# Who asks for the pages of values: SyncE's one list, or ScalarE between its own steps

## The chip, the cores and the metric

The kernel runs on one core of one Trainium2 chip. The metric is the device time of one execution in microseconds (us): the median of three runs is 1784.17 us. PE is the matrix engine, PEld its weight loads, DVE the vector engine, ACT the scalar engine (ScalarE), POOL the GpSimd engine and SP the sync engine, which here does nothing but ask for transfers.

## The reference

One inference step of a decoder with two layers, for a prompt of 512 tokens and for 8 sample sequences of 4 new tokens each. Each sequence has 2048 tokens behind it, whose keys and values lie in a paged cache: 16 pages of 128 tokens per sequence, named by a page table. What a layer computes, cut to its core:

```python
xn = rms_norm(h, attn_norm_w)
q_h, k_h, i_h, log_f, g_h, q_d, k_d, v_d = project(xn, w_in, lb, pos)
o_h, s_fin = hgrn2_recurrence(q_h, k_h, i_h, log_f, s0)        # gated linear recurrence, 4 heads
# differential attention, 4 heads, two softmax maps each; for the samples:
k_past = cache_k[l][page_table]; v_past = cache_v[l][page_table]
p = softmax(concat(q @ k_past, q @ k_new)); a = p[:, :, 0] - lam * p[:, :, 1]
o_d = a @ concat(v_past, v_new)
o = concat(rms_norm(o_h) * sigmoid(g_h), rms_norm(o_d) * (1 - lam_init))
h = h + o @ w_o
h = h + hier_moe(rms_norm(h, ffn_norm_w), ...)                  # top-2 of 4 experts in the top group of 4
```

A page of keys or of values is 128 tokens x 4 heads x 128 numbers in f32, so 256 KB.

## The kernel before

The program is written engine by engine: each engine has its own list of steps, with semaphores between them, and runs it in order. Both layers run the same program. A layer goes through the input projection (PE at L712), the prompt's attention together with the projection of the gates (PE L758, copied out by ACT at L1346 and L1348), then the stage that this change is about, here called the page stage, then the output projection (L1009) and the experts (L1058, L1082).

**The page stage** reads 128 pages of keys and 128 pages of values per layer. They are asked for four at a time: a *quad* is four pages of one sequence, 1.049 MB, each page by an issue of its own, after one read of four page numbers out of the page table into registers (TENSOR_LOAD, L613). There are 32 quads of keys, K0 to K31, and 32 of values, V0 to V31. On PE, DVE, ACT and POOL the stage is a loop over 146 numbered slots; a table says which step each engine takes in a slot. The tables:

- `SCORES` holds the slots in which PE multiplies the queries with the keys of one sequence (L816, 128 matmuls, one sequence of 4 quads at a time). Before it, DVE turns the key pages on the spot (L1651, two pages at a time).
- `SUM_UP` holds two slots: after four sequences and after eight, DVE takes maxima (L1675), ACT the exponentials (L1382), PE turns the probabilities (L838, five groups), and ACT copies each group from PSUM (L1388 four times, L1390).
- `VALUES` holds the slots in which PE multiplies probabilities with one quad of values (L859, 32 matmuls): V0 to V15 between slots 45 and 95, V16 to V31 at 107, 109, and so on to 137.
- Between these stand the items of the recurrence (HGRN): its levels (PE L966, L969, L972; DVE; POOL L2039), its keys (PE L889, ACT L1282), its state (PE L898), its four groups of rows. For a group of rows PE multiplies (L910, L912), ACT squares (L1287), DVE sums (L1609), ACT takes roots (L1294), DVE divides (L1613, L1616), and PE turns the result back (L921). After it come the samples' recurrent states, which POOL loads from memory (L2075), for PE at L987.

**Where pages land.** Keys go through a ring of four units of two quads (in `wslots`). Values go to seven homes (L451, `V_HOME`): home 0 lies in the tile that the trace names `heads`, homes 1 to 6 in `wslots`. V0 to V15 use homes 0, 1 and 2 in turn; V16 to V31 use homes 3 to 6 too, which are key units that are no longer needed.

**Who asks.** SP asks for all 64 quads of a layer, in one list that is fixed when the program is built (`page_order`, L479), and each quad waits until its home is free. For keys that is when the scores that read the unit before are done (`sq_ps`). V0 waits for the prompt's attention and its stored values, V1 and V2 for the scores of the third sequence, and every later quad of values until PE has used the quad that lay in the same home (`pv_ps`), or, for the first use of homes 3 to 6, for the scores of the seventh or the last sequence. A quad in this list that waits holds up all that stand behind it.

Of the kernel before, what the change touches and what calls it, by code (L numbers as in the profile page):

```python
# [21 lines left out]
L, D, S, DB, DT = 2, 1024, 512, 8, 4  # L22
# [7 lines left out]
NT = PT + 1  # L30
# [146 lines left out]
def build(nc, t_in, t_out):  # L177
# [4 lines left out]
    with ctx:  # L182
# [38 lines left out]
        vquad = [a.rearrange("p (j h n) -> p j h n", j=4, h=H) for a in (t_a[:, 4096:6144], w_a[:, 0:2048], w_a[:, 2048:4096])]  # L221
        NV = len(vquad)
# [77 lines left out]
        def small(name, shape, dt=F32):  # L300
# [5 lines left out]
        ptab = small("page_ids", (DB * NPG,), I32)  # L306
# [90 lines left out]
        first, par = sem("constants_then_final_w_loaded"), sem("params_loaded")  # L397
# [10 lines left out]
        st_v = sem("v_stored")  # L408
        fp_ps, fp_ok = sem("feat_proj_psum"), sem("feat_proj_ready")
        pa_qk, pa_max, pa_exp, pa_comb, pa_at, pa_ate, pa_pv, pa_od = (  # L410
            sem(x) for x in ("p_scores", "p_max", "p_exp", "p_mixed", "p_t_psum", "p_t_ready", "p_o_psum", "p_o_ready"))
# [41 lines left out]
        NPAR = 13  # L453
# [6 lines left out]
        def item(s):  # L460

            return ITEM_AT.get(s, (None, 0, 0))

        def unit_pages(w):

            n = w // 2
            in_order = UNIT_SLOT[2 * n] < UNIT_SLOT[2 * n + 1]
            return n, 8 * (w % 2 if in_order else 1 - w % 2)

        loads = {}  # L470
# [34 lines left out]
        def vn(l, v):  # L505

            return 17 * (GROUPS * l + v // 16) + v % 16 + 2
# [41 lines left out]
        def _(sp):  # L549
            with nc.allow_non_contiguous_dma(reason="small parameter columns"):  # L550
# [53 lines left out]
                for l in range(L):  # L604
                    for j in range(4 if l == 0 else 0, 7):
                        if l and j == 1:

                            sp.wait_ge(yg_in[NT - 1], 32 * l)
                        load_w(l * per + j)

                    def four_pages(g):

                        return nc.values_load_multi_w_load_instructions(  # L613
                            ptab[0:1, 4 * g:4 * g + 4], engines=(mybir.EngineType.SP,), min_val=0, max_val=t_in["cache_k"].shape[1] - 1,
                            skip_runtime_bounds_check_because="the page table names pages of the cache")[1]

                    def load_page(page, dst, cache, done):
                        sp.dma_start(dst, cache[l, bass.ds(page, 1)].rearrange("o p h n -> (o p) (h n)")).then_inc(done, 16)  # L618

                    for kind, q in page_order():  # L620
                        c, _count = loads[(l, kind, q)]
                        if kind == 0:
                            w = q // 2
                            if UNIT_AFTER[w] is None:
                                sp.wait_ge(*last_use(("in", l, 6 if w == 5 else 3 + w)))
                            else:
                                sp.wait_ge(sq_ps, DB * l + UNIT_AFTER[w] + 1)
                            n, first_page = unit_pages(w)
                            ids = four_pages((NPG * n + first_page) // 4 + q % 2)
                            for j in range(4):  # L630
                                load_page(ids[j], kring[:, UNIT_SLOT[w], 4 * (q % 2) + j, :], t_in["cache_k"], quad_loaded[c])
                        else:
                            if q == 0:
                                sp.wait_ge(pa_pv, 16 * (l + 1))
                                sp.wait_ge(st_v, 16 * NT * (l + 1))
                            elif q < NV:
                                sp.wait_ge(sq_ps, DB * l + 3)
                            else:
                                before = [v for v in range(q) if V_HOME[v] == V_HOME[q]]
                                if before:  # L640
                                    sp.wait_ge(pv_ps, vn(l, before[-1]))
                                else:
                                    sp.wait_ge(sq_ps, DB * l + (7 if V_HOME[q] < 5 else 8))
                            ids = four_pages(q)
                            for j in range(4):
                                load_page(ids[j], vquad[V_HOME[q]][:, j].rearrange("p h n -> p (h n)"), t_in["cache_v"], quad_loaded[c])
                    sp.wait_ge(sq_ps, DB * (l + 1))
                    sp.wait_ge(pv_ps, vn(l, max(v for v in range(NQ) if V_HOME[v] in (3, 4))))
                    load_w(l * per + 7)
                    sp.wait_ge(pv_ps, vn(l, max(v for v in range(NQ) if V_HOME[v] in (1, 2))))  # L650
                    load_w(l * per + 8)
                    sp.wait_ge(pv_ps, (l + 1) * 17 * GROUPS)
                    for q in range(3 * NE):
                        if q == 6:
                            sp.wait_ge(lg_ps, NT * (l + 1))
                        if q == 2:
                            sp.wait_ge(o_ok, 6 * (l + 1))
                            for b in range(DB - 3, DB):
                                sp.wait_ge(sh_st[b % 3], state_count(l, b))
                        load_w(l * per + 9 + q)  # L660

                    def extra(t):
                        sp.wait_ge(y_ps, 2 * TILES * (l + 1))
                        e = sp.value_load(exi[0:1, 0:MAXX][:, bass.ds(t, 1)], min_val=0, max_val=NE - 1)
                        for slot, what in ((2, "gate"), (3, "up")):
                            sp.dma_start(wslot(slot).rearrange("p (c u n) -> p c (u n)", c=DC // 2, u=2),
                                         t_in["w_" + what][l, bass.ds(e, 1)].rearrange("o (c p u) n -> p (o c) (u n)", p=P, u=2)
                                         ).then_inc(xw[l], 16)
                        sp.dma_start(wslot(4).rearrange("p (c n) -> p c n", c=4),
                                     t_in["w_down"][l, bass.ds(e, 1)].rearrange("o (c p) n -> p (o c) n", p=P)  # L670
                                     ).then_inc(xd[l], 16)
                        sp.wait_ge(xp[l], t * XP["all"] + XP["all"])
                    extra_tiles(sp, l + 1, extra)
# [552 lines left out]
        def _(act):  # L1226
# [65 lines left out]
            def rows_root(l, n):  # L1292
                act.wait_ge(hsum, PT * l + n + 1)
                A(rt16[:, n, :], ssq16[:, n, :], ACT.Sqrt, bias=con("eps"), scale=1.0 / HD).then_inc(hroot, 1)  # L1294

            act.wait_ge(first, 32)
            for l in range(L):
                norm_roots(2 * l)
# [36 lines left out]
                for g in range(32):  # L1335
# [28 lines left out]
                    if 2 <= v < 18:  # L1364
# [4 lines left out]
                            act.wait_ge(pa_pv, U - 1)  # L1369
                        A(aT[u % 2][:, 0:w], bank[4][:, 0:w], ACT.Copy).then_inc(pa_ate, 1)  # L1370

                for s in range(SLOTS):
                    hgrn(l, item(s - 1))
                    if item(s - 3)[0] == "out":
                        rows_root(l, item(s - 3)[2])
# [788 lines left out]
```

## Time and profile before

| | |
|---|---|
| median of 3 runs | 1784.17 us (1779.02 to 1793.12) |
| profiled execution | 1789.67 us, span 1788.0 us |
| mean granted clock of TensorE in it | 0.923 |
| busy: PE, PEld | 1535.6 us (86%), 826.7 us (46%) |
| busy: DVE, ACT, POOL | 648.4 us (36%), 273.3 us (15%), 159.4 us (9%) |
| transfers by hardware queues | 155650 packets, 377.10 MB |
| page stage, layer 0 | about 250 to 490 us of the span |
| page stage, layer 1 | about 1125 to 1366 us of the span |

Times below are in us from the start of the span. In a timeline a row is a run of like instructions of one engine: start, length, engine, line, operation, output<-input, count, and in brackets how long the engine sat idle ahead of it and what ended that. "SPq" and "ACTq" are the sequencers of SP and ACT, which issue transfers and wait on semaphores. A busy PE is not a PE at its peak, and the share of the 16 transfer engines can read above 1.

### The profile page before, as it was taken

Reading aid. Unit: us, or ns where it says so; the run is one execution under the profiler, and the core shown is the slowest. Engines: PE = TensorE matmul, PEld = TensorE weight load, DVE = VectorE, ACT = ScalarE, POOL = GpSimd, SP = SyncE. Lnnn points to the kernel's source line nnn. Section 1 sums busy time; section 2 is a strip of 40 time slices with the busy share of each in tenths; the row PEclk is TensorE's granted clock in tenths of the full one; section 3 lists DMA queues with packets and bytes.
Section 4 is the critical chain, followed back from the end, with each engine's and each line's share of the span. In section 5 each row is a group of like instructions: output and inputs, shape, how many; then the busy total and the mean of one; then the engine's idle time right before and its main releaser. Section 6 shows DMA issues by size and latency. Waiting matters only on the chain. (4 is left out here: it accounts for less than half of the span.)

```text
span 1788.0 us, 31105 instructions
## 1 busy us (share of the span) xinstructions
PE 1535.6 (86%) x12558; PEld 826.7 (46%) x12558; DVE 648.4 (36%) x1500; ACT 273.3 (15%) x594; POOL 159.4 (9%) x218
## 2 busy tenths in 40 slices
PE   6999996667699999999599999865687989999990
PEld 3457773445345334333244677634453553333330
DVE  2223757774413400000231167668542151000004
ACT  2112331012001011111111233110110100111112
POOL 1010000220200000000200000002111000000003
PEclk9999998788798999999799999977888979999995
DMA  8431138797850799899642121679979029989974
GB/s 249 162 135 48 48 129 291 274 367 259 288 217 27 290 410 411 340 411 411 239 176 78 67 95 48 210 250 350 341 250 349 39 96 390 412 339 412 411 295 174
DMA packets 172356, 437.45 MB, mean 245 GB/s; under 512 B 23922, under 2 KB 23923, under 8 KB 172211
## 3 DMA queue, kind: packets, MB, share of 16 engines
q1 hardware_dynamic: 155650, 377.10, 56.8%
q0 software_dynamic: 16560, 58.34, 8.7%
q8 instruction: 101, 1.65, 0.4%
q14 instruction: 45, 0.36, 0.1%
HBM read 402.75 MB, written 32.64 MB: 244 GB/s over the span
## 5 line engine op out<-in xcount | busy, mean ns | idle before, releaser
L1058 PE MATMUL bank<-wslots,heads 128*32 128x512 f32 (+2 forms) x1088 | 266.2, 593 | 7.5 <-DVE heads L1847 3.8
L758 PE MATMUL bank<-xT,wslots 128*128 128x272 f32 x1024 | 242.4, 393 | 1.5 <-ACT heads L1331 0.8
L758 PEld LDWEIGHTS bank<-xT,wslots 128*128 128x128 f32 x1024 | 191.4, 190 | 42.2 <-issue 4.9
L1058 PE MATMUL bank<-hgrn,heads 128*32 128x512 f32 (+2 forms) x704 | 182.8, 593 | 0.0
L1972 DVE TENSOR_TENSOR temps<-temps,bank 128x512 f32<-128x512 f32 x24 | 16.5, 688 | 449.4 <-PE bank L1058 449.4
L712 PE MATMUL bank<-wslots,xT 128*128 128x512 f32 x384 | 172.9, 604 | 5.8 <-DMA wslots<-in_w_in 4.2
L1651 DVE STREAM_TRANSPOSE wslots<-wslots 128x1024 f32<-128x1024 f32 x128 | 153.5, 1226 | 2.7 <-DMA wslots<-in_cache_k 1.8
L1082 PE MATMUL bank<-wslots,temps 128*32 128x512 f32 (+2 forms) x544 | 141.3, 594 | 1.4 <-ACT temps L1414 1.4
L1058 PEld LDWEIGHTS bank<-wslots,heads 128*32 128x32 f32 (+2 forms) x1088 | 85.6, 127 | 116.9 <-issue 112.2
L1009 PE MATMUL bank<-wslots,xT 128*128 128x512 f32 x256 | 116.0, 614 | 3.8 <-DVE xT L1721 3.8
L712 PEld LDWEIGHTS bank<-wslots,xT 128*128 128x128 f32 x384 | 72.5, 194 | 94.0 <-issue 89.4
L816 PE MATMUL bank<-wslots,smalls 32*32 32x512 f32 x2048 | 89.3, 722 | 25.8 <-DVE wslots L1651 24.5
L1058 PEld LDWEIGHTS bank<-hgrn,heads 128*32 128x32 f32 (+2 forms) x704 | 55.1, 122 | 76.9 <-issue 76.9
L1009 PEld LDWEIGHTS bank<-wslots,xT 128*128 128x128 f32 x256 | 50.0, 198 | 67.2 <-issue 62.9
L859 PE MATMUL bank<-wslots,heads 128*32 128x128 f32 x1472 | 58.5, 304 | 19.6 <-DMA wslots<-in_cache_v 15.4
L816 PEld LDWEIGHTS bank<-wslots,smalls 32*32 32x32 f32 x2048 | 38.5, 113 | 64.8 <-issue 32.3
L1082 PEld LDWEIGHTS bank<-wslots,temps 128*32 128x32 f32 (+2 forms) x544 | 43.6, 129 | 48.3 <-issue 45.8
L2044 POOL DMA_DIRECT2D y_scratch<-heads x24 | 13.7, 572 | 509.7 <-ACT heads L1411 509.7
L2039 POOL TENSOR_TENSOR hgrn<-hgrn 128x256 f32<-128x256 f32 (+1 forms) x56 | 44.3, 792 | 162.8 <-PE bank L975 103.4
L859 PEld LDWEIGHTS bank<-wslots,heads 128*32 128x32 f32 x1472 | 45.4, 123 | 26.3 <-DMA wslots<-in_cache_v 18.3
L1082 PE MATMUL bank<-xT,temps 128*32 128x512 f32 (+1 forms) x192 | 56.6, 594 | 0.0
L1082 PE MATMUL bank<-hgrn,temps 128*32 128x512 f32 (+1 forms) x256 | 56.4, 594 | 0.0
(319 smaller groups left out, 1697.0 us busy)
## 6 DMA issues: line engine op xcount, KB each, us to landing
wslots<-in_cache_k SPq DMA_DIRECT2D x256, 256.0 KB, 4.3
wslots<-in_cache_v SPq DMA_DIRECT2D x184, 256.0 KB, 4.8
wslots<-in_w_gate SPq DMA_DIRECT2D x20, 2048.0 KB, 16.7
wslots<-in_w_down SPq DMA_DIRECT2D x20, 2048.0 KB, 14.8
wslots<-in_w_up SPq DMA_DIRECT2D x18, 2048.0 KB, 15.9
wslots<-in_w_in SPq DMA_DIRECT2D x14, 2048.0 KB, 10.2
hgrn<-in_w_up SPq DMA_DIRECT2D x10, 2048.0 KB, 20.1
hgrn<-in_w_gate SPq DMA_DIRECT2D x10, 2048.0 KB, 15.5
```

The source lines that it names most:

```text
L712: x = mm(bank[2 + m % 2][:, :], xT[:, c, tok(i)], w[:, c, :], start=(c == 0), stop=(c == DC - 1))
L758: x = mm(bank[6 + g % 2][:, 0:HALF], w[:, c, h * P:(h + 1) * P], xT[:, c, half * HALF:(half + 1) * HALF], start=(c == 0), stop=(c == DC - 1))
L816: x = mm(bank[SCORE_BANKS[a]][32 * h:32 * h + 32, :], qp[r, q0:q0 + 32], kring[r, u:z + 1:z - u, :, c0:c0 + 32], start=(i == 0 and d == 0) ...
L859: x = mm(bank[5][32 * h:32 * h + 32, i * HD:(i + 1) * HD], ptq[:, 4 * q + j, 32 * h:32 * h + 32], vquad[V_HOME[v]][:, j, h, :], start=Fals ...
L1009: x = mm(bank[2 + s][:, :], oT[:, c, tok(i)], w[:, c, :], start=(c == 0), stop=(c == DC - 1))
L1058: x = mm(bank[2 + k][a:z, :], xeT[T_ % 2][:, c, a:z], weights((what, l, e), DC)[:, c, :], start=(c == 0), stop=(c == DC - 1))
L1082: x = mm(bank[5 + n][a:z, :], hT[T_ % 2][:, c, a:z], weights(("down", l, e), 4)[:, c, n * WB:(n + 1) * WB], start=(c == 0), stop=(c == 3))
L1651: tell(V.transpose(two, two), kt_ok)
L1972: link(V.tensor_tensor(hgt, silu[T_ % 2], bank[3][:, :], ALU.mult), hg_ok)
L2039: link(G.tensor_tensor(k[:, :, 0, :], k[:, :, 0, :], f[:, :, 1, 0:1].to_broadcast([P, j, b]), ALU.mult), hK)
L2044: G.dma_start(y_d[t * P:(t + 1) * P, :], yt[T_ % 2]).then_inc(y_st[T_ % 2], 16)
```

## The change

SP's list loses the quads of values and keeps the keys in the order that they had. A new step of ACT, `ask_values`, asks for one quad: the same wait as before, the read of the page numbers, four issues. A new table, `ASK_AT`, says at the start of which slot ACT takes it: V0 in slot 0, V1 and V2 after the third sequence's scores, every later one in the slot after PE used the quad that lay in the same home, never earlier than the ask before it.

```diff
+        def v_before(v):
+            return max([x for x in range(v) if V_HOME[x] == V_HOME[v]], default=None)
+        ASK_AT = {0: [0], SCORES[2] + 4: [1], SCORES[2] + 5: [2]}
+        for v in range(3, NQ):
+            free = SCORES[6 if V_HOME[v] < 5 else 7] + 5 if v_before(v) is None else VALUES[v_before(v)] + 1
+            ASK_AT.setdefault(max(free, max(ASK_AT)), []).append(v)
...
                     for kind, q in page_order():
-                        c, _count = loads[(l, kind, q)]
                         if kind == 0:
+                            c, _count = loads[(l, kind, q)]
...
-                        else:
-                            if q == 0:
...
-                            ids = four_pages(q)
-                            for j in range(4):
-                                load_page(ids[j], vquad[V_HOME[q]][:, j].rearrange("p h n -> p (h n)"), t_in["cache_v"], quad_loaded[c])
...
+            def ask_values(l, v):
+                c, _count = loads[(l, 1, v)]
+                if v == 0:
+                    act.wait_ge(pa_pv, 16 * (l + 1))
+                    act.wait_ge(st_v, 16 * NT * (l + 1))
+                elif v < NV:
+                    act.wait_ge(sq_ps, DB * l + 3)
+                elif v_before(v) is None:
+                    act.wait_ge(sq_ps, DB * l + (7 if V_HOME[v] < 5 else 8))
+                else:
+                    act.wait_ge(pv_ps, vn(l, v_before(v)))
+                ids = nc.values_load_multi_w_load_instructions(
+                    ptab[0:1, 4 * v:4 * v + 4], engines=(mybir.EngineType.Activation,), min_val=0, max_val=t_in["cache_v"].shape[1] - 1,
+                    skip_runtime_bounds_check_because="the page table names pages of the cache")[1]
+                for j in range(4):
+                    act.dma_start(vquad[V_HOME[v]][:, j].rearrange("p h n -> p (h n)"),
+                                  t_in["cache_v"][l, bass.ds(ids[j], 1)].rearrange("o p h n -> (o p) (h n)")).then_inc(quad_loaded[c], 16)
...
+                if l == 0:
+                    act.wait_ge(par, 16 * NPAR)
                 for s in range(SLOTS):
+                    for v in ASK_AT.get(s, ()):
+                        ask_values(l, v)
                     hgrn(l, item(s - 1))
```

Three places on ACT show what this gives. Lines are those of each program by itself (L1348 before is L1361 in the changed one, L1259 is L1253, L1282 is L1276, L1287 is L1281, L1294 is L1288, L1388 is L1405, L1390 is L1407; the new step is L1302 and L1306).

The first is the beginning of the page stage on ACT, before:

```order
L1348 ACTIVATE hgrn<-bank 128x272 [waits feat_proj_psum] x3
L1352 ACT_TABLE_LOAD
L1352 ACTIVATE smalls<-smalls,cst 128x16 [waits od_sums]
L1348 ACT_TABLE_LOAD
L1348 ACTIVATE hgrn<-bank 128x272 [waits feat_proj_psum] x3
L1259 ACTIVATE hgrn<-bank 128x512 [waits i_t_psum] x4
```

and now:

```order
L1361 ACT_TABLE_LOAD
L1361 ACTIVATE hgrn<-bank 128x272 [waits feat_proj_psum] x3
L1302 TENSOR_LOAD smalls [waits v_stored,p_o_psum,params_loaded]
L1306 ISA
L1306 DMA heads<-in_cache_v 128x512
...
L1253 ACTIVATE hgrn<-bank 128x512 [waits i_t_psum] x3
```

The ask for V0 stands behind the last copy of the gates' projection, where on SP it stood behind K5 alone and ahead of K6.

The second is the second softmax, from ACT's last exponential on, before:

```order
L1382 ACTIVATE smalls<-smalls 128x32
L1388 ACTIVATE heads<-bank 128x512 [waits s_values_psum,s_p_t_psum] x2
L1282 ACTIVATE temps<-bank 128x512 [waits h_update_psum,h_kt_psum]
L1388 ACTIVATE heads<-bank 128x512 [waits s_values_psum,s_p_t_psum] x2
L1390 ACTIVATE smalls<-bank 32x128 [waits s_values_psum,s_p_t_psum]
```

and now:

```order
L1399 ACTIVATE smalls<-smalls 128x32
L1405 ACTIVATE heads<-bank 128x512 [waits s_values_psum,s_p_t_psum] x2
L1302 TENSOR_LOAD smalls [waits s_scores_psum]
L1306 ISA
L1306 DMA wslots<-in_cache_v 128x512
...
L1276 ACTIVATE temps<-bank 128x512 [waits h_update_psum,h_kt_psum]
L1405 ACTIVATE heads<-bank 128x512 [waits s_values_psum,s_p_t_psum] x2
L1407 ACTIVATE smalls<-bank 32x128 [waits s_values_psum,s_p_t_psum]
```

Two asks, those for V21 and V22, stand between the second and the third copy of the turned probabilities.

The third follows at once: the groups of rows of the recurrence, before:

```order
L1287 ACTIVATE temps<-bank 128x512 [waits h_rows_psum]
L1294 ACT_TABLE_LOAD
L1294 ACTIVATE smalls<-smalls,cst 128x4 [waits h_sums]
L1287 ACTIVATE temps<-bank 128x512 [waits h_sums,h_rows_psum]
L1294 ACTIVATE smalls<-smalls,cst 128x4 [waits h_sums]
L1287 ACTIVATE temps<-bank 128x512 [waits h_sums,h_rows_psum]
```

and now:

```order
L1281 ACTIVATE temps<-bank 128x512 [waits h_rows_psum]
L1302 TENSOR_LOAD smalls [waits s_values_psum]
L1306 ISA
L1306 DMA wslots<-in_cache_v 128x512
...
L1288 ACT_TABLE_LOAD
L1288 ACTIVATE smalls<-smalls,cst 128x4 [waits h_sums]
L1302 TENSOR_LOAD smalls [waits s_values_psum]
...
L1281 ACTIVATE temps<-bank 128x512 [waits h_sums,h_rows_psum]
L1302 TENSOR_LOAD smalls [waits s_values_psum]
L1306 ISA
L1306 DMA heads<-in_cache_v 128x512
...
L1288 ACTIVATE smalls<-smalls,cst 128x4 [waits h_sums]
```

Six asks (V23 to V28) stand one by one between the squares and the roots of the four groups of rows; V29, V30 and V31 follow behind them. In the first part of the stage the asks for V3 to V20 stand among ACT's few steps of the recurrence; SP's list holds 32 asks for keys and nothing else.

## Rows read from the trace of the kernel before

**Rows 1.** One tile, the value pages: its issues, and who waited for them.

```profile
L618 SPq DMA_DIRECT2D wslots<-in_cache_v x184: 332/333/1404, 300.3 to 1348.1; - x184
...
  PE bank L859: 35.4, 11
```

**Rows 2.** Groups by line, 332 to 402 us: busy, mean ns | idle before, releasers.

```profile
L859 PE MATMUL bank<-wslots,heads 128*32 128x128 f32 x320 | 13.6, 308 | 11.1 <-DMA wslots<-in_cache_v 7.7 <-issue 3.4
...
L859 PE MATMUL bank<-heads 128*32 128x128 f32 x132 | 6.5, 350 | 12.0 <-DMA heads<-in_cache_v 12.0
```

**Rows 3.** Busy time in two stretches; the last three columns are clock, DMA share, GB/s.

```profile
332.00:402.00 70.00, 42.26 (x1340) 31.71 (x1344) 52.97 (x89) 5.46 (x9) 19.88 (x26) 0.83 1.01 359
...
440.00:452.00 12.00, 10.12 (x222) 7.77 (x214) 6.36 (x17) 0.90 (x2) 0.00 (x0) 1.00 1.06 392
```

**Rows 4.** Timeline of SP, layer 0: start, length, what it issued.

```profile
250.68 3.13 SPq L618 DMA_DIRECT2D heads<-in_cache_v  x4
258.73 41.01 SPq L618 DMA_DIRECT2D wslots<-in_cache_k  x48
300.26 4.46 SPq L618 DMA_DIRECT2D wslots<-in_cache_v  x8
...
335.61 2.39 SPq L618 DMA_DIRECT2D heads<-in_cache_v  x4
...
348.42 5.18 SPq L618 DMA_DIRECT2D wslots<-in_cache_k  x8
...
360.30 5.49 SPq L618 DMA_DIRECT2D wslots<-in_cache_k  x8
366.29 2.70 SPq L618 DMA_DIRECT2D heads<-in_cache_v  x4
```

**Rows 5.** Timeline of PE, layer 0.

```profile
287.14 6.87 PE L816 MATMUL bank<-wslots,smalls 32*32 32x512 f32 x128 [5.04 <-DVE wslots L1651]
...
330.26 1.08 PE L859 MATMUL bank<-heads 128*32 128x128 f32 x32
...
342.90 1.94 PE L859 MATMUL bank<-heads 128*32 128x128 f32 x32 [7.25 <-DMA heads<-in_cache_v]
...
430.44 1.96 PE L859 MATMUL bank<-wslots,heads 128*32 128x128 f32 x64
...
445.80 0.66 PE L921 MATMUL bank<-cst,temps 128*128 128x128 f32 x4 [0.84 <-DVE temps L1616]
...
460.77 0.65 PE L987 MATMUL bank<-hgrn 128*32 128x128 f32 x8 [4.91 <-DMA hgrn<-in_state_hgrn]
```

**Rows 6.** One line, L613, to 480 us: durations in ns, minimum/median/maximum.

```profile
L613 SPq TENSOR_LOAD <-smalls x60: 293/296/340, 233.1 to 473.4; - x60
```

**Rows 7.** Timeline of ACT, layer 0.

```profile
273.14 0.40 ACT L1348 ACTIVATE hgrn<-bank 128x272 f32<-128x272 f32 x1 [3.27 <-PE bank L758]
...
311.55 0.72 ACT L1382 ACTIVATE heads<-heads,smalls 128x512 f32<-128x512 f32 x1 [14.82 <-DVE smalls L1675]
...
423.57 0.60 ACT L1388 ACTIVATE heads<-bank 128x512 f32<-128x512 f32 x1 [1.27 <-PE bank L838]
424.42 0.60 ACT L1282 ACTIVATE temps<-bank 128x512 f32<-128x512 f32 x1 [0.26 <-PE bank L889]
425.43 0.60 ACT L1388 ACTIVATE heads<-bank 128x512 f32<-128x512 f32 x1 [0.42 <-PE bank L838]
...
430.55 0.60 ACT L1287 ACTIVATE temps<-bank 128x512 f32<-128x512 f32 x1 [2.39 <-PE bank L910]
...
443.81 0.30 ACT L1294 ACTIVATE smalls<-smalls,cst 128x4 f32<-128x4 f32 x1 [0.82 <-DVE smalls L1609]
```

**Rows 8.** One line, L1386, waits of ACT's sequencer, of which the first holds from the start.

```profile
L1386 ACTq EVENT_SEMAPHORE  x20: 17/17/17, 311.6 to 1300.6; - x20
```

More of the change, by code:

```diff
@@ L631, in _ @@
                                 load_page(ids[j], kring[:, UNIT_SLOT[w], 4 * (q % 2) + j, :], t_in["cache_k"], quad_loaded[c])
-                        else:
-                            if q == 0:
[L634 to L643, printed above, removed]
-                            ids = four_pages(q)
-                            for j in range(4):
-                                load_page(ids[j], vquad[V_HOME[q]][:, j].rearrange("p h n -> p (h n)"), t_in["cache_v"], quad_loaded[c])
                     sp.wait_ge(sq_ps, DB * (l + 1))
```

## The prediction
> **What bounds the kernel now.** I read the tile view of the value pages first, because it says who waits for what the change moves. PE sits idle 35.4 us for them, in 11 waits over both layers [rows 1], which is 2% of the execution: this is the whole pot, and it can be emptied only in part. Then I read where in the stage the waits lie. In layer 0 they fall between 332 and 402 us, the stretch in which V3 to V15 are multiplied: there PE waits 7.7 + 12.0 = 19.7 us for value pages [rows 2], the first time 7.25 us, for V3 [rows 5].
>
> Third comes the timeline of SP, for why the pages are late. PE was through with V0 at 330.26 + 1.08 = 331.34 [rows 5], and that frees V3's home; SP asks for V3 at 335.61 [rows 4], 4.3 us late, since key quads and their waits stand ahead. Two key quads whose home came free when PE ended the scores ahead of V0, at about 330.3 [rows 5], are asked for at 348.42 [rows 4], 18 us late, since V3 to V6 stand ahead. V9, at 366.29, stands behind two key quads that occupy SP from 360.30 for 5.49 us [rows 4]. So the one list does cost something, and the change takes that away.
>
> Fourth, I ask whether pages would come sooner if they were asked for sooner. In 332 to 402 us the share of the transfer engines is 1.01 and they move 359 GB/s [rows 3]: they are full already. In 440 to 452 us they move 392 GB/s [rows 3]. That leaves a gain, but a small one. DVE, which turns the keys, is busy 52.97 of those 70 us [rows 3], so keys that land sooner don't all count either.
>
> Last, the timeline of ACT, which takes on the work. It is busy 15% of the span, but in two places it stands on the path that sets the end of the stage, and there the new asks stand ahead of its own work.
>
> **The price of an ask.** On SP the read of four page numbers takes 0.296 us [rows 6], an issue 0.333 us at the median and 1.404 at most [rows 1]; V1 and V2 together, eight issues, took 4.46 us [rows 4], which is 2.23 for one quad, or 2.4 with the first read, which that row doesn't hold (4.46 + 0.3 = 4.76 for two). No page is asked for by ACT in this trace. I take SP's 2.4 us for ACT, as the nearest row, and for the range up to one issue in four at 1.404: 2.4 + 1.07 = 3.5 us. Below it, the four issues and the read alone are 4 x 0.333 + 0.296 = 1.6 us.
>
> **V0.** SP asks for it at 250.68 [rows 4], beside nothing else until the keys at 258.73. ACT comes to it only behind its last copy of the gates' projection, 273.14 + 0.40 [rows 7], which is when the keys for the third sequence are asked for as well (within SP's 41.01 us row [rows 4]). V0 itself is not wanted before 330.26. But its 1.049 MB take 2.7 us at 392 GB/s from the keys, and PE's third scores, at 287.14, wait 5.04 us for the turn of just these [rows 5]. Bounds: 0 and +2.7 us per layer; I take 2.0, since ACT's copy and read, 0.7 us, give the first key quad a lead. Two layers: **+4.0**.
>
> **V1 to V15, and the keys beside them.** ACT has room here: 5.46 us of 70 [rows 3]. V1 and V2 move by little, and have some 30 us from 300.26 [rows 4] until they are used. From 332 us on some 10 key quads and 13 value quads have to come, 23 x 1.049 = 24.1 MB: 67.2 us at 359 GB/s, 61.5 at 392. So the gain is between 0 and 5.7 us per layer; I take 3.5, since two queues that are both free to go on should fill gaps, and V3 comes 4 us sooner, but the keys released early now share the engines with the value pages that PE waits for. Two layers: **-7.0**.
>
> **V21 and V22, in the second softmax.** This is the clearest loss. ACT copies the second group at 423.57, the keys of the recurrence at 424.42 and the third group at 425.43 [rows 7]. PE can't turn the next group until the bank is copied, and everything behind it, the multiplication of V16 and later, waits for all five. Two asks at 2.4 us start at about 424.2, so the keys come to 428.9 instead of 424.42, the third group to some 429 instead of 425.43: +3.5 us per layer, after what ACT had waited there for PE is used up. With asks of 3.5 us it is +5.7; nothing hides it. Two layers: **+7.0**.
>
> **V23 to V28, between the squares and roots.** Each of these asks waits until PE has used the quad before in its home, the first of them V16, in use from 430.44 [rows 5], and then takes 2.4 us. The four squares and roots run from 430.55 to 443.81 + 0.30 [rows 7]. Six asks from 431.5 on are 6 x 2.4 = 14.4 us, that is to 445.9; with some 2 us for what ACT still waits for from PE and DVE in between the last root stands at 447.9 instead of 443.8. PE's last turn back stands behind it (445.80, with 0.84 us of waiting for DVE [rows 5]) and the samples' states behind that. +4.1 us per layer; bounds 2.1, if ACT's waits lie wholly inside the asks, and 10.7, with asks of 3.5 us. Two layers: **+8.2**.
>
> **The end of the stage.** V29 to V31 are asked for behind ACT's last root, beside the samples' states; PE waits 4.91 us for one of these [rows 5]. The values now come a little earlier or later against them, which can take from that wait or add to it; I take 0, within 3 us a layer each way.
>
> **The sum:** 4.0 - 7.0 + 7.0 + 8.2 = +12.2 us. Against the profiled execution's 1789.67 that gives 1801.9; the median of the three runs is 5.5 below that execution, and the sum against it gives 1784.2 + 12.2 = **1796**.
>
> **Rivals.** *The engines are full and a second queue changes nothing* (15%). For it: share 1.01 in the stretch [rows 3]. Against it: at 1.06 they moved 392 GB/s, so full is not one rate. Then the -7.0 falls away: 1803. The Trainium skill, "DMA: Bandwidth & Descriptors", section "Issuing engines are not separate DMA queues", says the same: transfers run on the same 16 engines whoever starts them, and several issuers save only the time of issuing. By that rule the change gives back only what SP's list costs, and the trace agrees as far as the share of 1.01 goes.
>
> *An ask on ACT is dearer than on SP* (21%): the price decides from about 3 us on. For it: SP's issues reach 1.404 us where the queue is behind [rows 1], and the stretch of 440 us is full [rows 3]. At 3.5 us it adds 2 x 1.1 in the softmax and 6 x 1.1 in the rows, 8.8 us per layer: 1796 + 17.6 = 1814, slower than before beyond doubt.
>
> *The asks don't hold ACT up* (19%): while the asks are being issued, ACT works on steps that it has already read, or it comes to the asks before its own work stands still. Then the softmax costs nothing, the rows cost 2.1 us a layer, and the keys and values, each with a list of their own, get 8 of the 19.7 us back per layer: 4.3 us for V3 and most of a key pair's 5.49 us at V9. 4.0 - 16 + 4.2 = -7.8: 1776, faster than before. Against it: ACT's first wait at L1386, which holds from the start, ran at 311.6 [rows 8], just after the exponential that had been held until 311.55 [rows 7], so ACT's sequencer does not run past a held step. The Trainium skill, "Perfetto Trace Analysis", section "Sequencer Loop", speaks for it: a sequencer pushes engine instructions into a queue and reads on. By that rule the asks would run ahead of waiting copies, and the row above differs from it.
>
> *It is hidden or evens out* (5%): the gains and losses cancel, 1784.
>
> **How the numbers follow.** The forecast has 40%; with its own bounds (V0 0 to 5.4, pages -11.4 to 0, rows 4.2 to 14, the end -6 to 6, not all at once) it holds 1782 to 1811. Over all cases the range is 1771 to 1816, which leaves out the far ends of the dear and of the free asks. What can be told from no change is about 1%, 17.8 us, so faster means under 1766 and slower over 1802. Faster: half of the free asks' case, with somewhat more than 8 us per layer got back, 0.10. Slower: 0.12 of the forecast's 40%, over half of the full engines, most of the dear asks, 0.34. The rest, 0.56, is the same.
>
> **What would show it.** In the changed profile: V0's issues at about 273.5 and the third scores waiting more than 5.04 us; PE's waits for value pages in the first half well under 19.7 us a layer, with the rate above 359 GB/s; the third copy of the second softmax some 3.5 us later against the second, with ACT's issues between them; six groups of four issues between the roots, and the last root more than 13.3 us behind the first square. Wrong would be: issues on ACT well off 0.333 us, copies that run while asks are pending, or pages that land no sooner though asked for sooner.

## The result: 1837.88 us, slower by 2.9%

The changed kernel takes 1837.88 us (median of 4 runs, 1834.93 to 1841.72) against 1783.58 for the kernel before in the same comparison: ratio 1.0285, 95% interval 1.0260 to 1.0311. Its profiled execution has a span of 1839.0 us against 1788.0, so the trace has 51.0 us to explain. The forecast was 1796, with a range up to 1816: the direction was right, the size was not, and one term had the wrong sign.

**The profile after.** The tile view of the value pages, which answers to [rows 1]: what an issue takes, and who waits.

```profile
L1306 ACTq DMA_DIRECT2D wslots<-in_cache_v x184: 339/340/2155, 297.8 to 1397.0; - x184
...
  PE bank L853: 31.4, 13
```

An issue on ACT costs what it costs on SP, 0.340 us against 0.333. PE's waits for value pages fell only from 35.4 to 31.4 us. The groups by line for 335 to 409 us, against [rows 2], which covered 332 to 402 us; the last of them is PE's step that takes the recurrence's keys from ACT:

```profile
L853 PE MATMUL bank<-wslots,heads 128*32 128x128 f32 x320 | 14.4, 323 | 12.1 <-DMA wslots<-in_cache_v 6.8 <-issue 5.4
L853 PE MATMUL bank<-heads 128*32 128x128 f32 x156 | 7.2, 342 | 7.5 <-DMA heads<-in_cache_v 7.3
L892 PE MATMUL bank<-hgrn,temps 128*128 128x128 f32 x8 | 2.1, 441 | 2.7 <-ACT temps L1276 2.7
```

The waits for value pages are 14.1 instead of 19.7 us, and still the stretch is longer. A wait of 2.7 us for ACT is new: before, PE waited for no copy of ACT between V0 and V15. Busy time by stretch, against [rows 3]: length, busy time of PE, PEld, DVE, ACT and POOL with the number of instructions, then the clock, the DMA share and GB/s:

```profile
335.00:409.00 74.00, 46.08 (x1365) 34.59 (x1368) 52.15 (x90) 5.95 (x10) 19.31 (x26) 0.81 0.95 342
333.00:410.00 77.00, 49.08 (x1457) 36.53 (x1437) 53.15 (x90) 5.95 (x10) 19.31 (x26) 0.81 0.93 334
410.00:443.00 33.00, 21.09 (x213) 13.75 (x215) 9.36 (x33) 7.02 (x18) 2.68 (x5) 0.66 0.53 184
443.00:482.00 39.00, 30.38 (x496) 22.38 (x492) 15.96 (x42) 4.68 (x9) 5.19 (x7) 0.85 0.78 265
```

In the first stretch the pages come at 342 GB/s, slower than the 359 of before. The second runs from V0 to V15 and answers to the first line below: the same bytes in 77 instead of 74 us, so 334 instead of 348 GB/s. In both PE is idle for 28 us (77.00 - 49.08 and 74.00 - 45.96); what has grown is its busy time. In the third stretch, that of the second softmax, the granted clock is 0.66; in the stretch of the kernel before that answers to it, it is 0.79:

```profile
330.00:404.00 74.00, 45.96 (x1443) 34.55 (x1436) 53.23 (x90) 6.06 (x10) 20.03 (x26) 0.82 0.98 348
404.00:431.00 27.00, 18.31 (x225) 12.06 (x229) 9.19 (x32) 7.42 (x18) 1.27 (x3) 0.79 0.67 221
```

SP and ACT's sequencer in layer 0, against [rows 4]: SP runs through its keys and is then free; ACT asks for V0 at 273.98 and for V3 at 335.19.

```profile
233.66 164.75 SPq L627 DMA_DIRECT2D wslots<-in_cache_k  x112
483.36 1.02 SPq L592 DMA_DIRECT2D wslots<-in_w_o  x2
```

```profile
273.98 1.89 ACTq L1306 DMA_DIRECT2D heads<-in_cache_v  x4
...
335.19 1.89 ACTq L1306 DMA_DIRECT2D heads<-in_cache_v  x4
337.94 5.42 ACTq L1306 DMA_DIRECT2D wslots<-in_cache_v  x8
346.90 2.10 ACTq L1306 DMA_DIRECT2D heads<-in_cache_v  x4
```

PE in layer 0, against [rows 5]: the third scores wait 8.03 us for DVE instead of 5.04; V3 is awaited for 5.47 us instead of 7.25, but now V4 and V5 are awaited too; V16 and V17 take 3.64 us instead of 1.96; and a state is awaited for 6.10 us, where the longest such wait in this layer was 4.91.

```profile
290.22 7.07 PE L810 MATMUL bank<-wslots,smalls 32*32 32x512 f32 x128 [8.03 <-DVE wslots L1668]
...
344.44 1.94 PE L853 MATMUL bank<-heads 128*32 128x128 f32 x32 [5.47 <-DMA heads<-in_cache_v]
...
351.48 1.94 PE L853 MATMUL bank<-wslots,heads 128*32 128x128 f32 x32 [4.15 <-DMA wslots<-in_cache_v]
...
356.88 1.34 PE L853 MATMUL bank<-wslots,heads 128*32 128x128 f32 x32 [2.60 <-DMA wslots<-in_cache_v]
...
442.73 3.64 PE L853 MATMUL bank<-wslots,heads 128*32 128x128 f32 x64
...
492.26 0.66 PE L981 MATMUL bank<-hgrn 128*32 128x128 f32 x8 [6.10 <-DMA hgrn<-in_state_hgrn]
```

ACT ahead of V15, where three asks stand among its own steps of the recurrence; then in the second softmax, against [rows 7]; then among the groups of rows:

```profile
397.57 3.21 ACTq L1306 DMA_DIRECT2D heads<-in_cache_v  x4
400.83 0.59 ACT L1270 ACTIVATE temps<-bank 64x512 f32<-64x512 f32 x1 [4.00 <-issue]
401.32 0.58 ACT L1276 ACTIVATE temps<-bank 128x512 f32<-128x512 f32 x1
401.35 6.71 ACTq L1306 DMA_DIRECT2D wslots<-in_cache_v  x8
...
429.54 0.60 ACT L1405 ACTIVATE heads<-bank 128x512 f32<-128x512 f32 x1 [1.27 <-PE bank L832]
430.01 4.16 ACTq L1306 DMA_DIRECT2D wslots<-in_cache_v  x8
434.27 0.60 ACT L1276 ACTIVATE temps<-bank 128x512 f32<-128x512 f32 x1 [4.13 <-issue]
434.76 0.59 ACT L1405 ACTIVATE heads<-bank 128x512 f32<-128x512 f32 x1
...
442.83 0.60 ACT L1281 ACTIVATE temps<-bank 128x512 f32<-128x512 f32 x1 [4.03 <-PE bank L904]
...
450.29 1.87 ACTq L1306 DMA_DIRECT2D heads<-in_cache_v  x4
452.20 0.30 ACT L1288 ACTIVATE smalls<-smalls,cst 128x4 f32<-128x4 f32 x1 [1.80 <-issue]
...
460.83 0.30 ACT L1288 ACTIVATE smalls<-smalls,cst 128x4 f32<-128x4 f32 x1 [1.76 <-DVE smalls L1626]
```

"<-issue" is the tell: ACT waits for nothing but its own sequencer, which is busy asking. So it is in the first half too: the copy that PE awaited for 2.7 us (401.32) stood behind the ask at 397.57. In the softmax the third copy comes 5.22 us after the second instead of 1.86, and the four squares and roots take 18.3 us (442.83 to 461.13) instead of 13.6 (430.55 to 444.11).

**Where the 51 us lie.** I cut each layer's stage at five points that the traces of all kernels have: from the ask for K0 to PE's first use of V0, to the end of V15, to the use of V16, to that of V27, to the end of V31. In us, layer 0 / layer 1:

| kernel | to V0 | V0 to V15 | V15 to V16 | V16 to V27 | V27 to V31 |
|---|---|---|---|---|---|
| before | 176.7 / 176.2 | 73.6 / 74.0 | 26.6 / 26.5 | 33.4 / 34.0 | 22.4 / 19.5 |
| after | 179.9 / 177.9 | 76.0 / 77.8 | 33.2 / 31.8 | 38.6 / 43.6 | 26.4 / 26.5 |
| after less before, both layers | +4.9 | +6.2 | +11.9 | +14.8 | +11.0 |
| of it PE idle | +3.6 | -0.1 | +6.8 | +7.1 | +7.9 |
| of it PE busy | +1.3 | +6.2 | +5.1 | +7.8 | +3.2 |

That is 48.8 us; another 2.7 lie between the two stages, and behind the second one 0.5 is made up. The last two rows split each difference by PE's busy time in the same stretches: 25.3 us are waits, and 23.5 us are the same matmuls taking longer. The granted clock is lower in the change: 0.65 and 0.69 instead of 0.78 from V15 to V16, 0.85 and 0.83 instead of 0.94 and 0.93 from V16 to V27. Over a whole execution it is 0.903 to 0.907 in the four of the change, and 0.915 or more in every one of the kernel before that has it on record.

Each row comes from one execution, and a stretch moves by some us from one to the next. From V0 to V15, the eight stretches of the four kernels in which SP asks for everything take 72.2 to 75.7 us, 73.8 on average. The sixteen of the eight kernels in which ACT asks for these quads, or for all of them but V0, take 72.7 to 78.4 us, 76.1 on average. So the loss there is nearer to 5 us over both layers, and the 6.2 of this one pair is within the spread.

### The profile page after: what moved, and what is told of

The parts are those of the page before. It is cut to its first block and busy times, and to the rows that moved or that the text cites. A ratio compares the mean times of both kernels' runs of the same rounds, so it can differ in the third digit from the quotient of the medians.

```text
span 1839.0 us, 31107 instructions
## 1 busy us (share of the span) xinstructions
PE 1562.1 (85%) x12558; PEld 844.4 (46%) x12558; DVE 648.3 (35%) x1500; ACT 272.7 (15%) x594; POOL 159.2 (9%) x218
## 5 line engine op out<-in xcount | busy, mean ns | idle before, releaser
L810 PE MATMUL bank<-wslots,smalls 32*32 32x512 f32 x2048 | 93.1, 741 | 24.9 <-DVE wslots L1668 23.3
L853 PE MATMUL bank<-wslots,heads 128*32 128x128 f32 x1472 | 67.7, 338 | 30.1 <-DMA wslots<-in_cache_v 20.6
L853 PEld LDWEIGHTS bank<-wslots,heads 128*32 128x32 f32 x1472 | 51.5, 136 | 38.6 <-DMA wslots<-in_cache_v 22.2
L1076 PEld LDWEIGHTS bank<-wslots,temps 128*32 128x32 f32 (+2 forms) x544 | 43.6, 129 | 48.3 <-issue 45.8
```

The source lines that it names most:

```text
L810: x = mm(bank[SCORE_BANKS[a]][32 * h:32 * h + 32, :], qp[r, q0:q0 + 32], kring[r, u:z + 1:z - u, :, c0:c0 + 32], start=(i == 0 and d == 0) ...
L853: x = mm(bank[5][32 * h:32 * h + 32, i * HD:(i + 1) * HD], ptq[:, 4 * q + j, 32 * h:32 * h + 32], vquad[V_HOME[v]][:, j, h, :], start=Fals ...
L1076: x = mm(bank[5 + n][a:z, :], hT[T_ % 2][:, c, a:z], weights(("down", l, e), 4)[:, c, n * WB:(n + 1) * WB], start=(c == 0), stop=(c == 3))
```

## Experiments

All edits are against the changed kernel, if nothing else is said. Each was timed beside the kernel before on the same chip, so what is compared here are the ratios to that kernel; the changed kernel's is 1.0285.

**One half on ACT.** ACT asks for V0 to V15 alone, the rest goes back to its place in SP's list; and the other way round.

```diff
-                        else:
+                        elif SP_ASKS(q):        # v >= 16; in the second kernel v < 16
...
                     for v in ASK_AT.get(s, ()):
-                        ask_values(l, v)
+                        if not SP_ASKS(v):
+                            ask_values(l, v)
```

> ACT asks for V0 to V15 alone; V16 to V31 go back to SP's list, at their old places. My theory: the change loses in three places, and up to the end of V15 it is 5.6 us in layer 0 and 5.4 in layer 1 behind the kernel before, so 1783.6 + 11 = 1795. The rival, that two queues at once make the transfer engines slower (342 GB/s in the first half against 359), puts nearly all of the loss into the half in which both queues are busy, which this kernel keeps: 1815 or more.

Measured: 1804.09 us against 1787.54, ratio 1.0092 (1.0057 to 1.0128).

> The other half: SP asks for keys and V0 to V15 as before, ACT for V16 to V31 alone. My theory: from V15's end on the change loses 15.9 us in layer 0 and 21.9 in layer 1, and 2.7 between the layers, since ACT's asks stand between its copies and roots and SP's load of w_o is no longer held up behind V31: 1783.6 + 40 = 1824. The rival of slower transfers: no keys are under way here, so about 1790.

Measured: 1828.73 us, ratio 1.0245 (1.0209 to 1.0281). So some 16 us of the loss belong to the first half and 41 (by the medians) to 44 (by the ratio) to the second, where hardly a key is under way: in this trace the last one of layer 0 lands at 395.95 us, 3.4 us after ACT's first ask. The second half came as expected, the first 5 us dearer than the 11 that I had read from the trace. The rival that puts nearly all of it on two queues running side by side falls.

**The second softmax.** The asks for V21 and V22 three slots later.

```diff
+        ASK_AT[SUM_UP[1] + 7] = ASK_AT.pop(SUM_UP[1] + 4)
```

> The change with the asks for V21 and V22 three slots later, behind ACT's five copies of the second softmax. My theory: from V15's end to V16's use the change takes 33.2 and 31.8 us where the kernel before takes 26.6 and 26.5, since the two asks stand between the copies and PE's clock falls while it waits; both go back to about 27: 1837.9 - 11 = 1827. The rival, that ACT's copies are late there since everything ahead is late: 1838.

Measured: 1829.23 us, ratio 1.0226 (1.0193 to 1.0260): the stretch from V15 to V16 takes 25.3 / 29.1 us. ACT's timeline in layer 0 has its copies as close as before, and the asks behind them:

```profile
423.36 0.60 ACT L1407 ACTIVATE heads<-bank 128x512 f32<-128x512 f32 x1 [1.27 <-PE bank L834]
424.21 0.60 ACT L1278 ACTIVATE temps<-bank 128x512 f32<-128x512 f32 x1 [0.26 <-PE bank L885]
425.23 0.60 ACT L1407 ACTIVATE heads<-bank 128x512 f32<-128x512 f32 x1 [0.41 <-PE bank L834]
...
428.16 5.17 ACTq L1308 DMA_DIRECT2D wslots<-in_cache_v  x8
433.37 0.60 ACT L1283 ACTIVATE temps<-bank 128x512 f32<-128x512 f32 x1 [5.42 <-issue]
```

In layer 0 the asks now hold up the first square instead, and V16 to V27 takes 42.7 us there (38.6 in the change): there part of the gain is only moved. In layer 1 it takes 38.8 instead of 43.6, so over both layers the trace shows no such move.

**The groups of rows.** V23 to V31 go back to SP (`SP_ASKS` is v >= 23).

> The change with the asks for V23 to V31 given back to SP, so that ACT asks for nothing while it squares and takes roots, and w_o stands behind V31 again. My theory: from V16 to V27 33.4 and 34.0 us as before instead of 38.6 and 43.6, and the end of the stage, from V27 on, 22.4 and 19.5 as before instead of 26.4 and 26.5: 1837.9 - 26 = 1812. The rival, that an ask costs ACT's work nothing there and only w_o's place counts: -11, 1827, with the roots as far apart as in the change.

Measured: 1811.81 us, ratio 1.0126 (1.0094 to 1.0159); V16 to V27 takes 32.7 / 33.9 us and the end of the stage 19.3 / 17.4, both as short as before or shorter. ACT's timeline in layer 0: the asks in the softmax still hold ACT up, and behind them squares and roots follow each other as in the kernel before, 13.56 us from the first to the end of the last.

```profile
428.14 4.17 ACTq L1323 DMA_DIRECT2D wslots<-in_cache_v  x8
432.42 0.60 ACT L1293 ACTIVATE temps<-bank 128x512 f32<-128x512 f32 x1 [4.15 <-issue]
...
439.29 0.60 ACT L1298 ACTIVATE temps<-bank 128x512 f32<-128x512 f32 x1 [2.33 <-PE bank L921]
...
452.55 0.30 ACT L1305 ACTIVATE smalls<-smalls,cst 128x4 f32<-128x4 f32 x1 [0.82 <-DVE smalls L1644]
```

The rival's 1827 falls: the asks there cost ACT's own work.

**The load of w_o.** In the one list it stood behind V31's ask; in the change it does not, and goes out at 483.36, ahead of V28's use at 492.68. In the kernel before it goes out at 475.82, 3.6 us behind V28's use at 472.25, so against V28 it is let go 12.9 us sooner, not 9 as the expectation has it.

```diff
-                    sp.wait_ge(pv_ps, vn(l, max(v for v in range(NQ) if V_HOME[v] in (3, 4))))
+                    sp.wait_ge(pv_ps, vn(l, 28))
```

> The change, with one wait on SP replaced: its load of w_o waits until PE has used V28, as it did in effect behind V31's ask in the one list. My theory: w_o, let go 9 us sooner against V28, takes the engines from the samples' states and V31, and the end of the stage (from V27 on 4.0 us longer in layer 0 and 7.0 in layer 1) goes back: 1837.9 - 11 = 1827. The rival, the states are late for another reason (V23 to V30 asked for later, beside them): 1838.

Measured: 1827.93 us, ratio 1.0215 (1.0172 to 1.0259), as expected; in the trace the end of the stage takes 24.4 / 23.9 us, which is 4.6 of the 11.0 us back. So w_o's place is a part of that loss, and the trace of this run doesn't show the other part. The kernel above, in which w_o stands in its old place and V23 to V31 are asked for by SP, has it all back.

**V0 at its old place** (`SP_ASKS` is v == 0).

> The change with V0 asked for by SP at its old place, behind K5. My theory: up to V0's use the change is 3.2 us late in layer 0 and 1.7 in layer 1, since V0 takes the engines from K10 and K11; that goes: 1837.9 - 5 = 1833. The rival, that the keys are late there for another reason: 1838.

Measured: 1830.73 us against 1790.16, ratio 1.0225 (1.0172 to 1.0278); V0's use comes at 176.6 / 177.8, which is 3.4 of the 4.9 us back. By time the gain is 0.6%, and the two intervals overlap a little, so it is only just clear of none.

**Keys held.** Are V4 and V5 late because K24 and K25 are asked for sooner?

```diff
+                            if w == 12:
+                                sp.wait_ge(pv_ps, vn(l, 3))
                             n, first_page = unit_pages(w)
```

> The change, with one wait added on SP: K24 and those behind it wait until PE has used V3, which is when the one list let them go. My theory: the value pages V4 and V5 came 6 and 9 us later than before because K24 and K25, 8 us sooner asked for, took half of the engines; with the wait V4 and V5 land as before and the loss of the stretch V0 to V15 (2.4 us in layer 0, 3.7 in layer 1) goes: 1837.9 - 6 = 1832. The rival, two queues are slower whatever the order: no change, 1838.

Measured: 1833.98 us, ratio 1.0247 (1.0208 to 1.0287); the intervals overlap that of the change, so by time this is not settled. V0 to V15 takes 75.2 / 75.3 us, about half of the 6.2 us back.

**The order alone, with one queue.** Two kernels with SP's one list: the kernel before with K24 and K25 moved ahead of V5 and V6, as the change asks for them; and with V3 moved ahead of K22 and K23.

```diff
-            return order + [(kind, q) for _, kind, q in sorted(late)]
+            order += [(kind, q) for _, kind, q in sorted(late)]
+            for k, v in ((24, 5), (25, 6)):     # the other kernel: (1, 3) ahead of (0, 22)
+                order.remove((0, k))
+                order.insert(order.index((1, v)), (0, k))
+            return order
```

> The kernel before (SP asks for everything, one queue), with K24 ahead of V5 and K25 ahead of V6 in the list, which is the order in which the changed kernel asks for them. If the order alone makes the stretch from V0 to V15 longer, V5 and V6 land some 3 and 5 us later and the stretch takes 2 us more in each layer, 1788; if it takes two queues that share the engines, nothing changes, 1784.

Measured: 1792.60 us against 1790.48, ratio 1.0012 (0.9992 to 1.0033), not to be told from no change; in the trace V0 to V15 takes 75.7 / 74.7 us, 2.1 and 0.7 more than before. The expected loss of 4 us is inside the interval, so whether the order alone costs something stays open.

> The kernel before (SP asks for everything), with V3 ahead of K22 and K23 in the list. It tests the gain on which the prediction counted: an earlier ask for V3. If the wait of 7.25 us for V3 is worth removing, V3 is asked for 4 us sooner and the stretch from V0 to V15 gets some 4 us shorter in each layer: 1776. My theory now, the engines are full until V15 has landed and the bytes up to there are the same, so V3's gain is lost again on the key quads and value quads behind it: 1784 within 4.

Measured: 1789.08 us against 1790.48, ratio 0.9998 (0.9976 to 1.0021): the 8 us that the first case expected are excluded, a gain of up to 4 is not. V0 to V15 takes 73.0 / 72.2 us, within the spread. PE's timeline in layer 0 shows where the time went, from V3 to V4:

```profile
339.54 1.08 PE L862 MATMUL bank<-heads 128*32 128x128 f32 x32 [3.04 <-DMA heads<-in_cache_v]
348.00 1.94 PE L862 MATMUL bank<-wslots,heads 128*32 128x128 f32 x32 [6.73 <-DMA wslots<-in_cache_v]
```

V3 is awaited for 3.04 us instead of 7.25 and V4, for which PE did not sit idle before, for 6.73. This is the earlier ask on which the forecast counted, by itself, and no gain shows.

**Two queues in the old order.** What is left of the idea when all else is mended:

```diff
+                            if w >= 12 and q % 2 == 0:
+                                sp.wait_ge(pv_ps, vn(l, {12: 3, 13: 5, 14: 7, 15: 10}[w]))
...
+                        elif SP_ASKS(q):        # v == 0 or v >= 16
```

> ACT asks for V1 to V15 alone; SP asks for V0 and for V16 to V31 at their old places, and holds each pair of key quads from K24 on until PE has used the quad of values whose home the next value quad ahead of the pair in the one list waited for (V3, V5, V7, V10). So two queues are used in the half in which the pages are short, in nearly the order of the one list. If order is all that the second queue changed, the stretch from V0 to V15 takes 73.6 and 74.0 us as before, and the time is that of the kernel before, 1784 to 1790. If two queues that share the engines are dearer in any order, the stretch stays at 75.5 to 78 us: 1793 to 1798. If the second queue, freed of the rest, gains what the prediction counted on (3.5 us a layer): 1777.

Measured: 1801.64 us against 1790.16, ratio 1.0056 (1.0021 to 1.0091); V0 to V15 takes 77.7 / 77.9 us. By the time and by that stretch it is the second case: dearer though the keys are held. The issues from 345.3 to 350.5 us in the kernel before, and of the same two quads, V6 and K24, in this kernel (345.3 to 348.2, which takes in the first page of K25), with the pages' median time to landing at the end:

```profile
heads<-in_cache_v SPq DMA_DIRECT2D x4, 256.0 KB, 3.5
wslots<-in_cache_k SPq DMA_DIRECT2D x4, 256.0 KB, 4.1
```

```profile
wslots<-in_cache_k SPq DMA_DIRECT2D x5, 256.0 KB, 6.6
heads<-in_cache_v ACTq DMA_DIRECT2D x4, 256.0 KB, 5.9
```

Both start at 345.7 and both are slow. By the last pages' landings V6 is whole at 355.6 instead of 351.3 and K24 at 355.8 instead of 355.0: the first of the two gives up 4 us and the second, asked for 2.7 us sooner, gains nothing. So two quads that are asked for together do share the engines. That this sharing is what costs the time is not shown, for three reasons. PE's waits for value pages between V0 and V15 are 32.1 us over both layers, where the kernel before has 35.4; new are 3.5 us of waits for copies of ACT, which stand behind its asks here too. V16's use is late as well, 31.1 / 31.1 us behind V15, though ACT asks for nothing there:

```profile
330.00:408.00 78.00, 47.56 (x1463) 36.06 (x1444) 52.24 (x90) 5.94 (x10) 19.31 (x26) 0.77 0.92 331
408.00:440.00 32.00, 23.38 (x225) 14.82 (x221) 9.58 (x33) 6.96 (x17) 2.47 (x4) 0.61 0.54 186
```

In the second of these stretches PE is idle for 8.6 us, and in that of the kernel before for 8.7: all that it takes longer is PE's busy time, at a clock of 0.61 instead of 0.79. And the ten executions, 1789.48 to 1810.57 us, follow the clock: the two at 0.921 took 1789.48 and 1791.67, and the kernel before, beside them, took 1792.69 and 1798.91 at 0.921. At one clock no loss is left to see; the profiled execution, 1808.02 at 0.911, is one of the slower ones. Why the clock is lower here than in the kernel with V0 to V15 on ACT (0.79 in the same stretch) I did not settle, nor whether the second queue, the held copies or the held keys bring it down.

**A version faster than both?** From the sharing of two queues: the kernel before, with V29 and V30 kept away from the third and fourth of the samples' states.

```diff
+                            if q in (29, 30):
+                                sp.wait_ge(pv_ps, vn(l, 27))
                             ids = four_pages(q)
```

> The kernel before, with V29 and V30 held on SP until PE has used V27. An attempt at a faster version from what the runs showed: transfers of two queues that run at once share the engines and both land late, and in the kernel before V28 to V30 run beside the third and fourth of the samples' states, for the first of which PE waits 4.91 us. If the states gain 2 us there and V29 and V30, not wanted for 10 us after V27, still come in time: 2 to 4 us faster over both layers, ratio 0.998. If the held quads only meet the later states: no change or 2 us slower.

Measured: 1785.81 us (12 runs) against 1787.86 (17 runs), ratio 0.9982 (0.9961 to 1.0003). It lies where it was expected and its interval just holds 1, so a gain is not shown. The first wait for a state shrinks, and later ones grow:

```profile
463.83 0.42 PE L989 MATMUL bank<-hgrn 128*32 128x128 f32 x8 [1.85 <-DMA hgrn<-in_state_hgrn]
...
475.68 0.65 PE L989 MATMUL bank<-hgrn 128*32 128x128 f32 x8 [4.24 <-DMA hgrn<-in_state_hgrn]
```

## Why the prediction was wrong, step by step

- **The step that failed: "V1 to V15, and the keys beside them", -7.0 us.** It measured +6.2, and nearer to +5 on the average of all traces. The gain was to come out of PE's waits, because two queues that are both free to go on fill gaps. PE's idle time from V0 to V15 did not shrink: 27.9 and 28.0 us against 28.0 and 28.0 before. Waits for value pages fell from 35.4 to 27.6 us there, and waits for ACT's copies, 4.5 us, and waits for which the profile names no releaser, 21.7 us instead of 15.2, took their place. "ACT has room here" went by its busy share; its few steps stood behind asks all the same. The prediction's own sign of being wrong, pages that land no sooner though asked for sooner, came in: V4, asked for 0.6 us sooner, was whole at 351.4 instead of 345.5. In the run with V3 first, too, what PE saves on V3 it waits on V4. The mended kernel shows how two quads share: V6 is whole 9.9 us after its first issue instead of 5.9, and K24 no sooner. The Trainium skill, "DMA: Bandwidth & Descriptors", section "Issuing engines are not separate DMA queues", says that transfers from different issuers run on the same 16 engines and interleave. The trace agrees. The forecast's rival "the engines are full" was right here as far as "no gain" goes, and did not have the loss, which is busy time of PE; what brings that about in this stretch stays open.
- **"The end of the stage", 0 within 3 us a layer.** It measured +11.0, 4.0 and 7.0 a layer, outside the bounds; 7.9 of it are waits of PE. The prediction followed the values and forgot what else stood behind them in SP's list: the load of w_o. It went out 3.6 us behind V28's use before and 9.3 us ahead of it in the change, beside the states and V31. The run with w_o put back returned 1.0285 - 1.0215 = 0.7%, 12.5 us, of which its trace shows 4.6 in this stretch.
- **No term for PE's clock.** The prediction priced each wait by its length alone and let PE's own steps take what they took before. They took 23.5 us longer, nearly half of the loss, at a lower granted clock (0.903 to 0.907 instead of 0.915 or more); only from V0 to V15 of layer 0 is its mean the same, 0.82, and does not tell why. The clock has the two levels 1.2 and 2.4 GHz. In the second softmax it fell to the lower one at the same place in both kernels, when PE had just waited 3.30 us for ACT's exponentials and ahead of the first ask (0.50 from 419 us before, from 426 us after). In the kernel before it was up again at 426 us; with the asks it stayed at 0.50 until 446, and V16 and V17 took 3.64 us instead of 1.96 [rows 5]. That the asks alone keep it down is not shown: in the mended kernel and in one layer of the run with V29 and V30 held ACT asks for nothing there, and the clock of that stretch is 0.61 and 0.68.
- **"V21 and V22, in the second softmax", +7.0.** Mechanism and size were right: the third copy came 3.36 us later against the second, 3.5 was said, and PE's idle time grew by 6.8 us. The stretch lost 11.9; the other 5.1 are busy time at the lower clock.
- **"V23 to V28, between the squares and roots", +8.2.** Again the mechanism: 18.3 instead of 13.6 us in layer 0, +4.7 where 4.1 was said. In layer 1 it is 8.2 (21.8 instead of 13.6); two of the six asks took 3.1 and 3.7 us there instead of 1.85. PE's idle time grew by 7.1 us, its busy time by 7.8. Giving these asks back to SP, with w_o, brought 1.0285 - 1.0126 = 1.6%, 28 us where 26 were expected.
- **"V0", +4.0.** It measured +4.9, of which 3.4 went back with V0's old place.
- **The price of an ask**, 2.4 us, held: 0.340 us an issue, 0.308 for the read. The rival of dear asks, 1814, falls at the median; single groups of four issues did take 3.1 and 3.7 us.
- **The rival of asks that don't hold ACT up** fell: ACT's copy at 434.27 waited 4.13 us for its own sequencer. The sign of the whole, slower, had 0.34.

The parts don't add up to better than a few us: taken back one at a time they give 0.6% for V0, 0.6 for the softmax, 1.6 for rows and w_o, 0.4 for the keys, 3.2% in all where the change lost 2.85, with 0.4 to 0.6% of uncertainty on each. Counted in waits alone the forecast does better: its terms for V0, the softmax and the rows, 19.2 us together, measured 17.5 as idle time of PE; the miss lies in the gain that did not come, in the end of the stage and in PE's busy time.

## What to carry to other kernels

An engine's share of busy time doesn't tell whether it can take on the asking: ACT was busy 15%, and two asks of 4.16 us together kept a copy of 0.60 us waiting for 4.13 where they stood in front of it. When a list is split in two, everything that stood behind the moved entries is let go too, so ask what each of those will now run beside. Where pages are consumed in a fixed order, a second queue made the first quad land 4 us later here and the second no sooner, so do not count on a gain from it. And before you lay a difference to waits, split it into the matrix engine's idle and busy time and compare executions at one granted clock: here nearly half of the loss was busy time.

## What the runs showed that was not expected

ACT's sequencer does run ahead of ACT, in these rows past steps that wait for nothing. In the trace after, issues at 380.95 and 381.44 lie between activations of one group of four that were handed over before:

```profile
380.47 0.63 ACT L1261 ACTIVATE temps<-temps 32x512 f32<-32x512 f32 x1 [55.41 <-DVE temps L1614]
380.95 0.34 ACTq L1306 DMA_DIRECT2D heads<-in_cache_v  x1
381.11 0.63 ACT L1261 ACTIVATE temps<-temps 32x512 f32<-32x512 f32 x1
381.44 1.05 ACTq L1306 DMA_DIRECT2D heads<-in_cache_v  x1
381.75 1.26 ACT L1261 ACTIVATE temps<-temps 32x512 f32<-32x512 f32 x2
```

Issues also begin under a copy that has started (430.01, the copy running from 429.54 for 0.60 us). What they delay is the next step, by the 4.2 to 5.2 us of two asks. And pages took longer to land with two queues at work: from 335 to 343 us the value pages' median in the change is 10.6 and 5.8 us, by home, against 4.7 and 4.2 before.
